# A one-core streaming encoder: the first stages in another order, the forget columns last

## The chip, the core and the metric

The kernel runs on one core of a Trainium2 chip, in float32 throughout. Time is device microseconds of one execution, as a median of several runs; the profile is one execution taken by the hardware profiler. The core's engines are TensorE (PE, with its weight loads as PEld), VectorE (DVE), ScalarE (ACT) and GpSimd (POOL); SyncE (SP) only issues DMAs. Every engine runs its own instructions strictly in order, and engines wait for each other on counting semaphores, so an instruction that waits holds back all that stands behind it on its engine.

## The reference

One layer for 256 new frames of one stream (prompt) and 16 frames each of 8 running streams (sample), 384 rows in all:

```
h  = rmsnorm(x, g_mix_pre)                         # 384 x 2048
p  = h @ w_in                                      # q, k, v (1024 each), f (16), u (1024), ga, gb (2048 each)
logf   = log_sigmoid(p_f + b_f);  c = cumsum(logf)  # over time; sample rows go on from cache_logf
a      = softmax(q.k/8 + c[t] - c[s], causal) @ v   # 16 heads of 64; sample rows also see 256 cached keys
pooled = trailing means over 2, 4, 8, 16 frames of u (one window per group of 256 columns) - u
m  = sigmoid(ga) * (a @ w_attn_up) + sigmoid(gb) * (pooled @ w_pool * pool_scale)
x  = x + rmsnorm(m @ w_out, g_mix_post);  h2 = rmsnorm(x, g_ffn_pre)
y  = x + rmsnorm(relu(h2 @ w_ff1)^2 @ w_ff2, g_ffn_post)
```

Outputs are y for both groups, the new k, v, logf and the last 15 rows of u.

## The kernel before

**Units.** Every weight comes in units of 512 KB (128 partitions x 1024 floats) through a ring of four buffers (`RING`). For unit u SP issues the load into `w_raw` once the low part of unit u-4 is made (`lo_ready`); ACT rounds it to `w_hi` once PE is done with unit u-4 (`unit_used`); DVE subtracts to get `w_lo`; PE runs hi x hi, hi x lo and lo x hi. ACT and DVE do this in `slot(n)`, which makes unit n+2 (`AHEAD`). A unit across all 384 rows is 24 matmuls of 384 columns, whatever its shape. The order of the units is a fixed numbering: `U_F` (2 units, forget columns), `U_U` (16, pool inputs), `U_POOL` (4, pool weights), `U_HP` (6 for each of 8 head pairs: two each for q, k, v), `U_GATE`, `U_OUT`, `U_FFN`. SP loads in that order, and each engine's program has its `slot` calls between its other work, so what an engine waits for ahead of a `slot` also holds back weights.

**First stage.** ACT squares each tile of x (128 rows, L870), DVE makes the reciprocal root of the mean (five small operations, L1200 to L1216) and scales the tile (L1223). When all three tiles are scaled PE transposes them column block by column block (L481, three tiles to one PSUM bank), ACT writes `ht_hi` with the gain `g_mix_pre` as scale (L879) and DVE writes `ht_lo` (L1233). The forget columns' matmuls run between the transposes. Then come the pool inputs, one group of 256 columns at a time in two PSUM banks, POOL's running sums (`windows`, L1679 and L1683), the pooled tile (`pool_lo`, L1314 to L1329), and the four pool units, whose results go to `brb` (ACT L925, DVE L1361).

**Forget values.** DVE works out `logf_t` in twelve dependent steps (`f_step`, L1280 to L1297). POOL then moves its sample part to `logf_all` (eight DMAs, L1660); DVE makes the running sum `ncs` (L1339, L1343); POOL stores that to DRAM (L1692). Later POOL loads the first head pair's cached keys (L1717), the bias rows from DRAM (L1724, L1731), masks them (L1735 to L1741), and loads the cached values (L1720). `logf_nat`, the transposed log forgets, goes to the output by two DMAs (L1696, L1697).

**Head pairs.** PE's `head_pair(hp)` runs the six units of pair hp with the attention of pair hp-1 between them: k and v turned back to rows and the prompt's scores after the first unit, the first cached keys turned (`cache_keys`, L595) after the second, and so on. In ACT's program the wait `act.wait_ge(nc_stored, 144)` stands ahead of `head_pair(U_HP + 6, 0, 1, 1, True)`, pair 1. On POOL `pool.wait_ge(logf_stored, 32)` stands ahead of the first `load_keys`.

Of the kernel before, what the change touches and what calls it, by code (L numbers as in the profile page):

```python
# [19 lines left out]
F32 = mybir.dt.float32  # L20
# [42 lines left out]
U_F = 0  # L63
U_U = U_F + 2
U_POOL = U_U + 4 * GROUPS
# [7 lines left out]
def streaming_encoder(nc, x_prompt, x_sample, cache_k, cache_v, cache_logf, state_pool,  # L73
# [54 lines left out]
    junk0 = place("junk0", [P, D], F32, BRB)  # L128
    u_new = place("u_new", [P, PC, BD * QS], F32, BRB)
# [26 lines left out]
    g_pre_t, pscale_t, g_fpre_t = (gains_t[:, n, :] for n in range(3))  # L156
# [70 lines left out]
    with ExitStack() as ctx:  # L227
# [33 lines left out]
        gain_psum, gain_ready = sem("gain_psum"), sem("gain_ready")  # L261
# [83 lines left out]
        def _(sp):  # L345
# [15 lines left out]
            sp.dma_start(gain_nat[:, 0, :], g_mix_pre.rearrange("o (k p) -> (o k) p", p=P)).then_inc(gains_landed, 16)  # L361
            sp.dma_start(gain_nat[:, 1, :], pool_scale.rearrange("o (k p) -> (o k) p", p=P)).then_inc(gains_landed, 16)
            sp.dma_start(gain_nat[:, 2, :], g_ffn_pre.rearrange("o (k p) -> (o k) p", p=P)).then_inc(gains_landed, 16)

            for n in range(2):
                load(U_F + n, 0, win(8 * n, 8, OFF_F, P), 8, P)
            for s, g in enumerate(ORDER):
                for n in range(4):
                    load(U_U + 4 * s + n, 0, win(4 * n, 4, OFF_U + 256 * g, 256), 4, 256)
# [53 lines left out]
        def _(pe):  # L423
# [46 lines left out]
            pe.wait_ge(pool_const, 1)  # L470
            pe.wait_ge(gains_landed, 48)
            for n in range(3):
                last = pe.transpose(ps[:, 0, n * KD:(n + 1) * KD], gain_nat[:, n, :], ident[0:KD, 0:KD])
            last.then_inc(gain_psum, 1)
            pe.wait_ge(xn_ready, TT)

            def turn_x(k):
                if k >= 6:
                    pe.wait_ge(ht_lo_ready, k - 5)
                for t in range(TT):  # L480
                    last = pe.transpose(ps[:, 2 + k % 6, t * P:(t + 1) * P],  # L481
                                        x_sb[:, t, k * P:(k + 1) * P], ident[:, :])
                last.then_inc(ht_psum, 1)


            for k in range(6):
                turn_x(k)
            for n in range(4):
                for k in range(6 + 4 * n, min(10 + 4 * n, KD)):
                    turn_x(k)  # L490
                pe.wait_ge(ht_lo_ready, 4 * n + 4)
                across(U_F + n // 2, 0, 0, 1, 8 * (n // 2), 8, ht_hi, ht_lo, KD - 1, (n % 2,))

# [1325 lines left out]
```

## Time and profile before

| | us |
|---|---|
| median of 3 runs (lowest, highest) | 1995.15 (1991.63, 1996.02) |
| span of the profiled execution, first to last instruction | 1988.1 |
| PE busy in it | 1927.2 (97%) |
| DVE, ACT, POOL busy | 843.4, 652.1, 191.3 |
| DMA moved | 268.68 MB, 135 GB/s |

The profiled execution has no other time of its own than its span of 1988.1 us; the median of the runs lies 7.05 us above that, which is what lies around the first and last instruction and the spread between runs. PE is busy in nearly every slice, so what matters is where it is not: the start, and the few places where it waits for another engine. Matmuls overlap in the records: one of 384 columns has a duration of about 0.34 us and the next starts 0.17 us after it. So a stretch of PE is read by starts, not by durations.

### The profile page before, as it was taken

The numbers are of one execution on the slowest core, as the hardware profiler recorded it, in microseconds if no ns is written. First come the engines' busy times: TensorE is split into PE (matmuls) and PEld (weight loads), VectorE is DVE, ScalarE is ACT, GpSimd is POOL, SyncE is SP. The second block draws the span as 40 slices with busy tenths as digits, with TensorE's granted clock in tenths as the row PEclk, the third lists the DMA queues.
The fourth block names the chain that finished last, engine by engine and source line by source line (L and its number), as shares of the span: only waits on it lengthen the run. The fifth ranks groups of instructions, "written<-read, shape, count | busy, mean of one in ns | idle before, by whom it ended". The sixth has DMA issues, their size and how long they took to land.

```text
span 1988.1 us, 27417 instructions
## 1 busy us (share of the span) xinstructions
PE 1927.2 (97%) x10576; PEld 1782.9 (90%) x10576; DVE 843.4 (42%) x1064; ACT 652.1 (33%) x896; POOL 191.3 (10%) x242
## 2 busy tenths in 40 slices
PE   5999999999999999996999999999999999999998
PEld 5999999889999998886989989899899898998996
DVE  6544444343433323336344443443444434434346
ACT  6334334343222323325323323223233232232332
POOL 0733333311110001001000000000000000000000
PEclk9999999999999999998999999999999999999999
DMA  9768889757787597332343443433434434334342
GB/s 172 150 145 184 188 174 122 199 133 132 104 135 134 114 85 253 128 126 83 122 144 116 138 128 114 139 115 124 141 115 137 128 113 140 117 123 140 116 136 98
DMA packets 231626, 268.68 MB, mean 135 GB/s; under 512 B 15314, under 2 KB 181426, under 8 KB 230545
## 3 DMA queue, kind: packets, MB, share of 16 engines
q1 hardware_dynamic: 216272, 235.98, 48.9%
q0 software_dynamic: 15296, 31.90, 5.3%
q8 instruction: 41, 0.67, 0.1%
q14 instruction: 17, 0.13, 0.0%
HBM read 260.69 MB, written 7.08 MB: 135 GB/s over the span
## 4 chain that ended last, share of the span: by engine, by line
PE 90%; DMA 7%; DVE 1%; ACT 1%; issue 0%; SPq 0%; DVEq 0%; ACTq 0%
PE ps L441 17%; PE ps L442 17%; PE ps L443 17%; PE ps L461 11%; PE ps L460 11%; PE ps L462 11%; DMA w_raw<-in_w_in_dram 7%; PE ps L595 1%; DVE w_lo L1183 1%; ACT w_hi L865 1%; PE ps L661 1%; PE ps L612 0%; PE ps L666 0%; PE ps L800 0%; PE ps L583 0%
## 5 line engine op out<-in xcount | busy, mean ns | idle before, releaser
L1183 DVE TENSOR_TENSOR w_lo<-w_raw,w_hi 128x1024 fp32r<-128x1024 f32 x438 | 543.1, 1264 | 573.8 <-ACT w_hi L865 573.6
L441 PE MATMUL ps<-ht_hi,w_hi 128*128 128x384 f32 x2064 | 697.6, 338 | 9.3 <-DVE w_lo L1183 7.6
L442 PE MATMUL ps<-ht_lo,w_hi 128*128 128x384 f32 x2064 | 691.0, 335 | 0.0
L443 PE MATMUL ps<-ht_hi,w_lo 128*128 128x384 f32 x2064 | 691.0, 335 | 0.0
L865 ACT CAST w_hi<-w_raw 128x1024 fp32r<-128x1024 f32 x438 | 450.3, 1049 | 655.1 <-PE ps L462 382.1
L441 PEld LDWEIGHTS ps<-ht_hi,w_hi 128*128 128x128 f32 x2064 | 388.3, 188 | 12.8 <-DVE w_lo L1183 8.9
L442 PEld LDWEIGHTS ps<-ht_lo,w_hi 128*128 128x128 f32 x2064 | 388.4, 188 | 0.5
L443 PEld LDWEIGHTS ps<-ht_hi,w_lo 128*128 128x128 f32 x2064 | 388.3, 188 | 0.0
L461 PE MATMUL ps<-w_lo,z_hi 128*128 128x512 f32 x768 | 302.6, 394 | 0.0
L460 PE MATMUL ps<-w_hi,z_hi 128*128 128x512 f32 x768 | 301.1, 392 | 1.0 <-DVE w_lo L1183 1.0
L462 PE MATMUL ps<-w_hi,z_lo 128*128 128x512 f32 x768 | 298.2, 388 | 0.0
L460 PEld LDWEIGHTS ps<-w_hi,z_hi 128*128 128x128 f32 x768 | 144.2, 188 | 34.7 <-DVE w_lo L1183 1.4
L462 PEld LDWEIGHTS ps<-w_hi,z_lo 128*128 128x128 f32 x768 | 144.2, 188 | 32.2
L461 PEld LDWEIGHTS ps<-w_lo,z_hi 128*128 128x128 f32 x768 | 144.4, 188 | 28.4
L1609 DVE TENSOR_TENSOR ybuf<-ps,ybuf 128x512 f32<-128x512 f32 x96 | 66.4, 692 | 138.7 <-PE ps L462 138.6
L1592 DVE TENSOR_TENSOR z_sq<-z_relu 128x768 f32<-128x768 f32 x32 | 30.7, 958 | 218.9 <-ACT z_relu L1151 218.9
L1151 ACT ACTIVATE z_relu<-ps 128x768 f32<-128x768 f32 x32 | 26.0, 814 | 232.1 <-PE ps L443 232.1
L461 PE MATMUL ps<-w_lo,mt_hi 128*128 128x512 f32 x192 | 75.7, 394 | 0.0
L460 PE MATMUL ps<-w_hi,mt_hi 128*128 128x512 f32 x192 | 75.3, 392 | 0.0
L462 PE MATMUL ps<-w_hi,mt_lo 128*128 128x512 f32 x192 | 74.5, 388 | 0.0
L460 PEld LDWEIGHTS ps<-w_hi,mt_hi 128*128 128x128 f32 x192 | 36.0, 188 | 8.4
L462 PEld LDWEIGHTS ps<-w_hi,mt_lo 128*128 128x128 f32 x192 | 36.0, 188 | 8.1
(226 smaller groups left out, 1125.6 us busy)
## 6 DMA issues: line engine op xcount, KB each, us to landing
w_raw<-in_w_ff_dram SPq DMA_DIRECT2D x256, 512.0 KB, 4.1
w_raw<-in_w_in_dram SPq DMA_DIRECT2D x130, 512.0 KB, 9.1
w_raw<-in_w_out_dram SPq DMA_DIRECT2D x32, 512.0 KB, 4.0
kc<-in_cache_k_dram POOLq DMA_DIRECT2D x8, 1024.0 KB, 11.5
vc<-in_cache_v_dram POOLq DMA_DIRECT2D x8, 1024.0 KB, 10.7
w_raw<-in_w_attn_up_dram SPq DMA_DIRECT2D x16, 512.0 KB, 5.8
bias_s<-ncs_dram POOLq DMA_DIRECT2D x64, 48.0 KB, 6.3
out_dram<-z_gain SPq DMA_DIRECT2D x6, 512.0 KB, 2.7
```

The costliest lines, as they stand in the source:

```text
L441: pe.matmul(out, wh[:, k, cols], x_hi[:, kk, :], start=(kk == 0), stop=False)
L442: pe.matmul(out, wh[:, k, cols], x_lo[:, kk, :], start=False, stop=False)
L443: last = pe.matmul(out, wl[:, k, cols], x_hi[:, kk, :], start=False, stop=(kk == k_last))
L460: pe.matmul(out, x_hi[:, kk, rows], wh[:, k, :], start=(kk == 0), stop=False)
L461: pe.matmul(out, x_hi[:, kk, rows], wl[:, k, :], start=False, stop=False)
L462: last = pe.matmul(out, x_lo[:, kk, rows], wh[:, k, :], start=False, stop=(kk == k_last))
L595: last = pe.transpose(ps[:, TP[x], n * P:(n + 1) * P], kc[:, tile, :], ident[:, :])
L865: nc.scalar.copy(w_hi[:, u % RING, :], w_raw[:, u % RING, :]).then_inc(hi_ready, 1)
L1151: nc.scalar.activation(z_relu[:, :, :], ps[:, b:b + 2, 0:T], ACT.Relu).then_inc(relu_ready, 1)
L1183: nc.vector.tensor_tensor(w_lo[:, u % RING, :], w_raw[:, u % RING, :], f32(w_hi[:, u % RING, :]), ALU.subtract).then_inc(lo_ready, 1)
L1592: nc.vector.tensor_tensor(z_sq[:, :, :], z_relu[:, :, :], z_relu[:, :, :], ALU.mult).then_inc(sq_ready, 1)
L1609: nc.vector.tensor_tensor(ybuf[:, t, cols], ps[:, bank, :], ybuf[:, t, cols], ALU.add).then_inc(o_added, 1)
```

## The change

It reorders the stages up to the second head pair.

- The gain row `g_mix_pre` comes as the first DMA, one row of 8 KB; PE spreads it over 128 partitions by four matmuls with a row of ones, DVE copies the result to `g_pre_r`, and the scaling of x multiplies by root and gain in one operation.
- A tile of x is transposed as soon as it is scaled (`turn_x(t)`, 16 transposes); `ht_hi` and `ht_lo` are written in pieces of 4 blocks x 128 rows.
- The pool inputs come first, in two sets of 512 columns (2 KB rows, 8 units each, four PSUM banks each); the two forget units stand behind them, ahead of the pool units.
- The twelve forget steps are spread between the pool units; the moves to `logf_all`, the running sum `ncs` and its store stand in the first head pair. The transposes of `logf_t` stand between pair 0 and pair 1, and the two stores of `logf_nat` behind POOL's first `load_values`. The wait for them moves from POOL to ACT, ahead of pair 1.
- POOL's first loads (pool state, cached log forgets, b_f) wait until x has landed. ACT loads its root table ahead of the first tile.

```diff
@@ (order of units)
-U_F = 0
-U_U = U_F + 2
-U_POOL = U_U + 4 * GROUPS
+U_U = 0
+U_F = U_U + 16
+U_POOL = U_F + 2
@@ (SP)
+            sp.dma_start(g_pre_1[:, :], g_mix_pre).then_inc(gpre_landed, 16)
...
+            def pool_inputs(g):
+                for q in range(8):
+                    load(U_U + 8 * g + q, 0, win(2 * q, 2, OFF_U + 512 * (1 - g), 512), 2, 512)
@@ (PE)
+            pe.wait_ge(ones_ready, 1)
+            pe.wait_ge(gpre_landed, 16)
+            for n in range(4):
+                pe.matmul(ps[:, 4 + n, :], ones[0:1, 0:P], g_pre_1[:, 512 * n:512 * n + 512],
+                          start=True, stop=True).then_inc(gpre_psum, 1)
+
+            def turn_x(t):
+                pe.wait_ge(xn_ready, t + 1)
+                for g in range(4):
+                    if t == 1:
+                        pe.wait_ge(gpre_ready, g + 1)
+                    elif t == 2:
+                        pe.wait_ge(ht_lo_ready, g + 1)
...
+            pe.wait_ge(ht_lo_ready, 8)
+            for q in range(8):
+                if q % 2 == 0:
+                    pe.wait_ge(ht_lo_ready, 8 + q // 2 + 1)
+                across(U_U + q, 0, 4, 4, 2 * q, 2, ht_hi, ht_lo, KD - 1)
...
@@ (PE, between head pair 0 and 1)
+            pe.wait_ge(f_dve, 12)
+            for t in range(TT):
+                last = pe.transpose(ps[:, 4, t * H:(t + 1) * H], logf_t[:, t * P:(t + 1) * P], ident[0:H, 0:H])
+            last.then_inc(fnat_psum, 1)
+            pe.wait_ge(fnat_saved, 1)
             head_pair(U_HP + 6, 0, 1, 1, True)
@@ (ACT, between head pair 0 and 1)
             act.wait_ge(pool_stored, 144)
             act.wait_ge(nc_stored, 144)
+            act.wait_ge(logf_stored, 32)
             head_pair(U_HP + 6, 0, 1, 1, True)
@@ (DVE)
+            def normed_x(t):
...
+                nc.vector.scalar_tensor_tensor(out=x_sb[:, t, :], in0=x_sb[:, t, :], scalar=rstd[:, 0, t:t + 1],
+                                               in1=g_pre_r[:, :], op0=ALU.mult, op1=ALU.mult).then_inc(xn_ready, 1)
...
+            for t in range(TT):
+                normed_x(t)
+            for g in range(4):
+                turned_lo(0, g)
             slot(-2, 0)
+            for g in range(4):
+                turned_lo(1, g)
+            turned_lo(2, 0)
             slot(-1, 0)
@@ (POOL, ahead of the first load_keys)
             pool.wait_ge(nc_stored, 144)
-            pool.wait_ge(logf_stored, 32)
@@ (POOL)
             load_keys(0)
             load_bias(0)
             load_values(0)
+            pool.wait_ge(fnat_saved, 1)
+            pool.dma_start(lfp_v, logf_nat[:, 0:2, :]).then_inc(logf_stored, 16)
+            pool.dma_start(lfs_v, logf_nat[:, 2, :]).then_inc(logf_stored, 16)
```

What stands in a row on POOL before, from the last pool store to the first head pair's loads (the stores of `logf_nat` stand well ahead of this, between two windows):

```order
L1704 DMA out_dram<-u_nat 15x1024 x8
L1710 MEMSET qp_112 128x512 [waits pool_stored,unit_used]
...
L1717 DMA kc<-in_cache_k_dram 128x16x128 [waits dve_const,logf_stored,nc_stored]
L1724 DMA bias_p<-ncp_dram 128x512
L1731 DMA bias_s<-ncs_dram 32x1x384 x8
L1735 AFFINE_SELECT bias_122<-bias_p 128x256 [waits bias_landed]
L1738 AFFINE_SELECT bias_p<-bias_p 128x2x128
L1741 TENSOR_TENSOR bias_s<-bias_s,mask_new 128x2x128
L1720 DMA vc<-in_cache_v_dram 128x16x128
```

And with the change, on POOL at the same place:

```order
L1764 DMA out_dram<-u_nat 15x1024 x8
L1768 DMA logf_all<-logf_t 16x16 [waits f_dve]
L1768 DMA logf_all<-logf_t 16x16 x7
...
L1782 DMA ncs_dram<-ncs 8x2x384 [waits ncs_ready]
L1782 DMA ncs_dram<-ncs 8x2x384 x7
L1787 DMA kc<-in_cache_k_dram 128x16x128 [waits dve_const,nc_stored]
...
L1805 AFFINE_SELECT bias_124<-bias_p 128x256 [waits bias_landed]
...
L1790 DMA vc<-in_cache_v_dram 128x16x128
L1831 DMA out_dram<-logf_nat 128x2x16 [waits fnat_saved]
L1832 DMA out_dram<-logf_nat 128x16
```

The moves to `logf_all` and the stores of `ncs` now stand ahead of the first load of cached keys, and the stores of `logf_nat` last of all.

On ACT at the start of pair 1, before (the cast is that of the pair's third unit):

```order
L1000 COPY vt<-ps 128x384 [waits unit_used]
L865 CAST w_hi<-w_raw 128x1024 [waits raw_landed2,unit_used,nc_stored,pool_stored]
L933 COPY v_nat<-ps 128x384 [waits tp_full1]
L941 ACT_TABLE_LOAD
L941 ACTIVATE s_p,esum<-s_p,nmx 128x128 [waits nmx_ready]
```

And with the change:

```order
L1041 COPY vt<-ps 128x384 [waits unit_used]
L885 CAST w_hi<-w_raw 128x1024 [waits raw_landed2,logf_stored,unit_used,nc_stored,pool_stored]
L974 COPY v_nat<-ps 128x384 [waits tp_full1]
L982 ACT_TABLE_LOAD
L982 ACTIVATE s_p,esum<-s_p,nmx 128x128 [waits nmx_ready]
```

The cast has one semaphore more to wait for, `logf_stored`.

On DVE with the change, from the third pool unit's result to the second unit of pair 0 (before, the two results of the last pool unit were followed by `L1183 TENSOR_TENSOR w_lo` four times and no forget step):

```order
L1407 COPY un_p<-ps 16x512 [waits unat_psum] x2
L1411 COPY u_nat<-ps 128x512 [waits unat_psum] x2
L1225 TENSOR_TENSOR w_lo<-w_raw,w_hi 128x1024 [waits hi_ready]
L1385 TENSOR_SCALAR brb<-ps,gains_t 128x384 [waits brb_psum]
L1385 TENSOR_SCALAR brb<-ps,gains_t 128x384 [waits unit_used]
L1414 TENSOR_TENSOR f_abs<-f_abs,f_exp 16x384
L1416 TENSOR_TENSOR f_abs<-f_abs,f_log 16x384 [waits f_act,f_dve]
...
L1421 SCALAR_TENSOR_TENSOR ncp<-ones,logf_t 16x256 [waits f_dve]
L1225 TENSOR_TENSOR w_lo<-w_raw,w_hi 128x1024 [waits hi_ready] x2
L1542 SCALAR_TENSOR_TENSOR ncs<-ones,logf_all 128x272 [waits aux_saved,logf_new_in]
```

The last five forget steps and both running sums now stand behind the last pool result and inside pair 0.

## Rows read from the trace of the kernel before

**Rows 1.** The page: span, and the busy time of PE and others.

```profile
span 1988.1 us, 27417 instructions
PE 1927.2 (97%) x10576; PEld 1782.9 (90%) x10576; DVE 843.4 (42%) x1064; ACT 652.1 (33%) x896; POOL 191.3 (10%) x242
```

**Rows 2.** Busy time in stretches, window ends first, then PE, PEld, DVE, ACT, POOL, granted clock, DMA share, GB/s.

```profile
20.00:40.00 20.00, 19.42 (x118) 18.28 (x119) 16.42 (x41) 12.25 (x21) 0.00 (x0) 1.00 1.02 88
...
120.00:140.00 20.00, 18.87 (x109) 18.58 (x108) 9.04 (x12) 7.18 (x11) 10.35 (x20) 1.00 0.60 151
```

**Rows 3.** The chain that ended last: start us, us, what.

```profile
24.68 2.12 PE ps L481 x12
...
28.92 1.31 PE ps L481 x12
...
123.72 1.13 issue
124.84 0.41 PE ps L441
155.33 0.87 PE ps L583 x4
160.38 0.88 PE ps L595 x8
```

**Rows 4.** Timeline of the start: start us, us, engine, what, idle before.

```profile
7.88 0.19 ACT L870 ACTIVATION_READ_ACCUMULATOR junk<-x_sb 128x1 f32 x1
12.70 0.15 DVE L1200 TENSOR_SCALAR var<-ssq 128x1 f32<-128x1 f32 x1 [0.96 <-ACT junk L870]
13.96 1.29 DVE L1223 TENSOR_SCALAR x_sb<-x_sb,rstd 128x2048 f32<-128x2048 f32 x1
20.21 4.10 PE L481 MATMUL ps<-ident,x_sb 128*128 128x128 f32 x18 [3.42 <-DVE x_sb L1223]
```

**Rows 5.** Groups by line and shape on DVE.

```profile
L1560 DVE SCALAR_TENSOR_TENSOR xres<-ybuf,rstd,xres 128x1024 f32<-128x1024 f32 x6 | 7.3, 1278 | 0.0
L1609 DVE TENSOR_TENSOR ybuf<-ps,ybuf 128x512 f32<-128x512 f32 x96 | 66.4, 692 | 138.7 <-PE ps L462 138.6
```

**Rows 6.** Timeline of DVE: forget steps, and the running sum.

```profile
48.51 0.54 DVE L1291 TENSOR_TENSOR f_abs<-f_abs,f_exp 16x384 f32<-16x384 f32 x1
50.82 0.55 DVE L1297 TENSOR_TENSOR logf_t<-f_neg,f_abs 16x384 f32<-16x384 f32 x1
63.74 1.07 DVE L1339 TENSOR_TENSOR_SCAN ncs<-ones,logf_all 128x272 f32<-128x272 f32 x1 [3.78 <-DMA logf_all<-logf_t]
64.85 2.17 DVE L1343 COPY ncs<-ncs 128x16 f32<-128x16 f32 x7
```

**Rows 7.** Timeline of POOL.

```profile
51.66 3.89 POOL L1660 DMA_DIRECT2D logf_all<-logf_t  x8 [45.84 <-DVE logf_t L1297]
68.43 4.52 POOL L1692 DMA_DIRECT2D ncs_dram<-ncs  x8
82.36 0.76 POOL L1696 DMA_DIRECT2D out_dram<-logf_nat  x1
135.62 1.23 POOL L1717 DMA_DIRECT2D kc<-in_cache_k_dram  x1
151.05 1.20 POOL L1720 DMA_DIRECT2D vc<-in_cache_v_dram  x1
```

**Rows 8.** DMA issues from 0 to 130 us: KB each, median us to landing.

```profile
ncs_dram<-ncs POOLq DMA_DIRECT2D x8, 24.0 KB, 2.6
logf_all<-logf_t POOLq DMA_DIRECT2D x8, 1.0 KB, 3.7
out_dram<-un_p POOLq DMA_DIRECT2D x1, 60.0 KB, 2.2
out_dram<-logf_nat POOLq DMA_DIRECT2D x1, 16.0 KB, 2.5
```

**Rows 9.** The tile vc: its DMA's us from issue to landing.

```profile
DMA to landing us min/median/max: 7.2/10.1/13.8
```

More of the change, by code:

```diff
@@ new lines, in _ @@
+            pe.wait_ge(gpre_landed, 16)
[9 more added lines that the diff above has]
+                        pe.wait_ge(ht_lo_ready, g + 1)
+                    for c in range(4):
+                        k = 4 * g + c
+                        last = pe.transpose(ps[:, 4 * (t % 2) + g, c * P:(c + 1) * P],
+                                            x_sb[:, t, k * P:(k + 1) * P], ident[:, :])
+                    last.then_inc(ht_psum, 1)
@@ L523, in _ @@
+            pe.wait_ge(hist_saved, 2)
+            pe.wait_ge(aux_saved, 2)
+            for q in range(8):
+                across(U_U + 8 + q, 0, 0, 4, 2 * q, 2, ht_hi, ht_lo, KD - 1)
+            pe.wait_ge(u_saved, 2)
+            for n in range(2):
+                across(U_F + n, 0, 7, 1, 8 * n, 8, ht_hi, ht_lo, KD - 1)
             for s, g in enumerate(ORDER):
@@ L865, in slot, with square_x @@
                 nc.scalar.copy(w_hi[:, u % RING, :], w_raw[:, u % RING, :]).then_inc(hi_ready, 1)
-            for t in range(TT):
+            act.wait_ge(ones_ready, 1)
+            nc.scalar.activation(root_warm[:, :], ones[:, 0:TT], ACT.Sqrt)
+            def square_x(t):
                 act.wait_ge(x_landed[t], 16)
@@ new lines, in _, with f_step @@
+            for q in range(8):
+                slot(U_U + 8 + q, 0)
+                if q == 3:
+                    pool_lo(0, ORDER[0])
+                elif q == 6:
+                    pool_lo(1, ORDER[1])
+            slot(U_F, 0)
+            slot(U_F + 1, 0)
+            dve.wait_ge(unit_used, U_F + 2)
+            dve.wait_ge(bf_landed, 16)
+            steps = [0]
+            def f_step(ins):
+                steps[0] += 1
+                ins.then_inc(f_dve, 1)
+                dve.wait_ge(f_dve, steps[0])
@@ L1485, in head_pair, with new_forgets @@
                     out_sample(a)
-            head_pair(U_HP, 0, 0, 0, False)
+            def new_forgets():
+                dve.wait_ge(logf_new_in, 128)
+                dve.wait_ge(aux_saved, 1)
+                nc.vector.tensor_tensor_scan(ncs[:, 0:PAST + QS], ones[:, :], logf_all[:, :], 0.0,
+                                             ALU.mult, ALU.subtract).then_inc(ncs_ready, 1)
+                dve.wait_ge(ncs_ready, 1)
+                for b in range(1, BD):
+                    last = nc.vector.tensor_copy(ncs[:, PAST + QS * b:PAST + QS * (b + 1)],
+                                                 ncs[:, PAST:PAST + QS])
+                last.then_inc(ncs_ready, 1)
+            slot(U_HP, 0)
+            slot(U_HP + 1, 0)
+            new_forgets()
+            slot(U_HP + 2, 0)
+            slot(U_HP + 3, 0)
+            keys(0, 0)
+            slot(U_HP + 4, 0)
+            slot(U_HP + 5, 0)
+            dve.wait_ge(fnat_psum, 1)
+            nc.vector.tensor_copy(logf_nat[:, :, :].rearrange("p t h -> p (t h)"),
+                                  ps[:, 4, 0:TT * H]).then_inc(fnat_saved, 1)
             head_pair(U_HP + 6, 0, 1, 1, True)
@@ L1712, in _ @@
             last.then_inc(q_zero, 1)
+            pool.wait_ge(ncs_ready, 2)
+            for b in range(BD):
+                pool.dma_start(ncs_dram[:, b, :, :],
+                               ncs[H * b:H * (b + 1), :]).then_inc(nc_stored, 16)
             pool.wait_ge(nc_stored, 144)
-            pool.wait_ge(logf_stored, 32)
             def load_keys(a):
```

326 lines of the change are left out of this document (148 added, 178 removed).

## The prediction

> **What bounds the kernel now.** I read the page first: PE is busy 1927.2 of 1988.1 us [rows 1], so a change that only moves work can win or lose only where PE stands still. The stretches place these spots in the part that is changed [rows 2]: PE works 19.42 us of 20 between 20 and 40 us, and 18.87 between 120 and 140. The chain of waits names them [rows 3]: PE does not start before x has been scaled, loses a little while its transposes wait for `ht_lo`, then runs without a break up to 123.72, where 1.13 us pass until the first head pair (start 124.84; called H below). After that PE is unbroken again up to the key transposes L595 at 160.38, which is H + 35.5. A unit takes PE 4.18 us (156.20, the end of L583, to 160.38) [rows 3]. So before, PE's clock is the clock of the kernel, and DVE, ACT and POOL are hidden. The question for each moved step is whether it still is.
>
> **Clock of the start.** PE's first 18 transposes take 4.10 us after 3.42 us of idling, 0.228 each; later twelve take 1.31 us, 0.109 each [rows 3, 4]. That is the lower (1.2 GHz) and the upper (2.4 GHz) level, and the first stretch at the lower level cost 4.10 - 18 x 0.109 = 2.1 us. I take 2.1 us as the price of each start from a longer standstill, 0 as its other bound. The granted clock column shows 1.00 there all the same [rows 2], so for this the spacing is what to read.
>
> **The start with the change.** The gain row lands at about 3.4 us: the first issue at 1.0 and 0.2 to 0.5 more, then 2.2 us as the nearest small DMA [rows 8]. Two float32 matmuls of 256 columns take 0.87 us [rows 3], so four of 512 take 3.5 us at the upper level and 7.0 at the lower; mixed, they end near 9.5, and the copy of the last piece (0.69 as a 512-column row [rows 5]) makes it 10.2 (7.6 to 11.1). Before, the first tile's squares were ready at 8.07 [rows 4]; they now wait for DVE, in whose program all four copies stand first. From there each tile takes 1.26 us of small steps (12.70 to 13.96 [rows 4]) and the scaling. That is now scalar_tensor_tensor, which takes 1.278 us for 1024 columns [rows 5], so 2.5 for 2048, where the old one took 1.29 [rows 4]. Three tiles, 3.7 us each, chained since ACT's root and DVE's scaling alternate: 10.2 + 11.1 = 21.3. Only then does DVE turn to `ht_lo`: nine pieces of 512 columns at 0.6 to 0.69 and one weight unit of about 1.2 stand ahead of PE's first matmul: 28 us. Before, matmuls began at 26.8, with 18 transposes still to come (18 x 0.109 = 2.0 us), all of which are done now. PE will have idled some 4 us, so the 2.1 us of the lower level come on top: +1.2 - 2.0 + 2.1 = **+1.3 us** (-2.8 to +2.5). The squares of three tiles no longer compete with POOL's loads, but x was not what the third tile waited for in the new order: DVE's chain is. The 2 KB rows save nothing on the path either, since PE had no wait for weights after 26.8.
>
> **Pool inputs and pool units.** The matmuls are the same number, in sets of 8 units; `hist_saved` and `aux_saved` have a whole unit (4.18 us) to hide their copies, and POOL's sums for the first two groups have 8 units. The last two groups are late: their pooling stands behind both forget units and three forget steps (0.55 each [rows 6]) on DVE, and the pooled tile, its high part, a weight unit on ACT and the first `brb` follow one after the other. I lay that at 5.5 to 6 us after the forget units, where PE has one pool unit (4.2) to do: a wait of about 1.3 us, and 0.5 more at the third unit, where the reciprocal stands ahead: **+1.8** (0 to +3). At the end DVE has the reciprocal, the four copies and the weight unit in a row ahead of the last two `brb`, which now start about 1.9 us later relative to PE: **+1.9** (0 to +3). So H comes at 124.84 + 5.0.
>
> **The forget values behind H.** Five forget steps take 51.37 - 48.51 = 2.9 us [rows 6]: H + 2.9. POOL's eight moves start 0.3 later and issue for 3.9 [rows 7]: H + 7.1. Before, DVE saw the last one 8.2 us after the last issue (55.54 to 63.74 [rows 6, 7]); the median is 3.7 [rows 8]. I take 5: H + 12.1. Sum and copies, 63.74 to 67.02: H + 15.4. The weight unit that DVE makes next must be there at H + 4 x 4.18 = 16.7; 1.2 us for it just fits. At 8.2 instead of 5 PE would wait 3 us. Call it **0** (0 to +3).
>
> **The key loads, and the wait moved to ACT.** POOL stores `ncs` (4.5 us of issue [rows 7], landing 2.6 [rows 8]; the queue is busy, so 4): H + 23.9. Then come keys, bias and masks up to the load of values, 15.4 us in the trace (135.62 to 151.05 [rows 7]): H + 39.3. Before, this was reached at H + 26.2. Behind the 1.2 us issue of vc come the two stores of `logf_nat`, 1.3 us of issue; their own landing is 2.5 us [rows 8], which makes H + 44.3. The megabyte of vc, issued just ahead of them, lands 7.2 to 13.8 us after its issue [rows 9]: H + 46.5 to 53. SP's loads are stopped by then (the ring is full), so I take 8 us: H + 47.3. No row here shows a small store behind a large load, so 44.3 and 53 stay as the ends, and I stand nearer to vc's own landing, since the stores are issued right behind it on the same queue.
>
> The Trainium skill (DMA: Bandwidth & Descriptors, Queues, rings and completion order) says that each DMA engine consumes the descriptors of one ring in the order in which they stand there. By it the stores cannot end before vc has, so the case of H + 44.3 falls away and the wait is 3 us longer than with the store's own 2.5 us; the rule speaks against the change.
>
> ACT waits for those two stores ahead of the third unit of pair 1. Behind the wait stand that unit's `w_hi`, `v_nat` and the exponentials; DVE waits for the `w_hi` with `keys_back` behind it; PE waits for `keys_back` at its key transposes. PE gets there at H + 35.5 and, with the round trip through `logf_nat` between the pairs (three transposes, a small copy, two handovers: **+0.6**, 0.3 to 1.0), at H + 36.1. After the stores land, ACT's cast (1.05), DVE's unit (1.2) and copy (0.6) make 3 us: H + 50.3. Wait: **+14.2 us** (8.6 with the logf moves at 3.7 and all small landings at their least; 19.6 with 8.2, 6 and 11). PE has then stood long enough to begin at the lower level: **+2.1** (0 to 2.1). Even without the moved wait the bias alone would come at about H + 38.7, 3 us late.
>
> **Sum.** 1.3 + 1.8 + 1.9 + 0 + 0.6 + 14.2 + 2.1 = +21.9 us on a span of 1988.1, so 2010. From pair 2 on the order is the old one and PE-bound, so nothing gives it back. On the median: 1995.15 + 22 = **2017 us**.
>
> **Rivals.**
> - *The wait on ACT is short.* It would be if the stores landed by H + 33; each of six steps would have to run 2 us shorter than its row. Then the bias (3 us), the pools and the start are left: +3 to +10, 2003. For it: DMA landings vary by a factor of three in these rows. Chance 0.09.
> - *Faster.* The start is the one place that can win. If DVE's scaling cost 1.29 as before (-3.7) and the gain row were ready at 8.1 (-2.1), with no lower level (-2.1), the start would be -6.6 and, with the pool gaps hidden, the kernel wins if also the stores land by H + 33: 1990. It decides at a start of -6 us and ACT's wait under 1 us. Against it: the 1024-column row [rows 5] and six steps in line. Chance 0.03, and 0.03 for an even result within 0.2%.
> - *Weights become the bound.* Between 20 and 40 us DMA moved 88 GB/s at a share of 1.02 [rows 2], while PE takes 0.524 MB per 4.18 us, 125 GB/s. The forget units hid that before (they were in the ring already). If the slow stretch lasts as long in the new order, with pool inputs needed at once, 6.0 us per unit against 4.18 over some five units costs 9 us more: 2026. Against it: four units are landed before PE begins, and 2 KB rows are larger. Chance 0.08.
> - The forecast: 0.77.
>
> 0.2% (4 us) is about what can be told from no change. **Range**: forecast from +11 to +31, with the low end of the start and wait bounds not all together: 2006 to 2027; it leaves out half of the short-wait case, both of the even and faster ones, and some of the weight case: about 0.2. Chances: faster 0.03, same 0.03, slower 0.94.
>
> **What would show it.** Right: a PE gap of 9 to 20 us in pair 1 at the key transposes, ended by DVE's `k_nat`, with ACT idle until the `logf_nat` stores land; the stores landing behind vc; first matmul at 26 to 29 us; H at 127 to 133; scaling at 2.5 us. Wrong: H before 124 us, or `logf_nat` landing within 33 us of H, or gaps of PE on `w_lo` fed by late DMAs in the pool inputs.

## The result

The changed kernel takes 2017.34 us (median of 4 runs, 2014.89 to 2023.37) against 1994.18 us (4 runs, 1991.63 to 1996.02) of the kernel before, run beside it: ratio 1.0118, interval 1.0101 to 1.0136, slower by 1.2%. The forecast was 2017. The profiled execution of the changed kernel took 2015.59 us, with a span of 2013.6: 25.5 us more than the span of before [rows 1].

Two lines of the changed kernel's page, to be read beside [rows 1], and four stretches, to be read beside [rows 2] (columns as there; the granted clock stands right behind the busy times of the five engines):

```profile
span 2013.6 us, 27430 instructions
PE 1939.3 (96%) x10583; PEld 1789.6 (89%) x10583; DVE 847.0 (42%) x1063; ACT 649.3 (32%) x892; POOL 190.8 (9%) x243
```

```profile
20.00:40.00 20.00, 14.30 (x77) 13.65 (x78) 18.65 (x38) 9.93 (x15) 0.00 (x0) 0.91 0.79 159
120.00:140.00 20.00, 16.66 (x86) 16.05 (x85) 15.19 (x20) 5.67 (x10) 10.37 (x22) 0.91 0.70 142
...
160.00:180.00 20.00, 7.75 (x48) 7.29 (x46) 0.00 (x0) 0.00 (x0) 8.10 (x14) 0.77 0.53 140
180.00:200.00 20.00, 15.90 (x98) 14.87 (x99) 11.37 (x29) 11.15 (x26) 4.25 (x6) 0.80 0.76 96
```

PE is busy 12.1 us longer although it does the same matmuls (and seven instructions more): part of the loss is not standing still but working at the lower clock level. The granted clock is 0.91, 0.91, 0.77 and 0.80 in these stretches, and 1.00 in the same four of the kernel before. The 0.77 belongs to the standstill itself: PE does nothing after 167.75 us, and the granted clock is 1.00 from 166 to 170, 0.62 from 170 to 174 and 0.50 from 174 to 184. Between 160 and 180 us ACT and DVE do nothing at all. The eight longest things that PE waited for from 0 to 220 us (us in total, times, longest):

```profile
PE ps L609 <- DVE k_nat L1429: 16.4, 1, 16.4
PE ps L492 <- DVE x_sb L1270: 4.5, 1, 4.5
PE ps L448 <- DVE ht_lo L1275: 3.5, 1, 3.5
PE ps L480 <- DMA g_pre<-in_g_mix_pre_dram: 2.9, 1, 2.9
PE ps L448 <- DVE brb L1385: 2.7, 1, 2.7
PE ps L492 <- DVE ht_lo L1275: 2.2, 1, 2.2
PE ps L552 <- ACT brb L966: 1.4, 1, 1.4
PE ps L552 <- DVE brb L1385: 0.6, 1, 0.6
```

One stop, at the key transposes (L609 now, L595 before), is most of it. The chain of waits leads to it (start us, us, what):

```profile
10.06 0.70 DVE g_pre_r L1263
...
19.08 2.35 DVE x_sb L1270
...
28.06 0.66 PE ps L448
28.72 0.32 PE ps L449
```

```profile
132.75 3.39 POOL logf_all L1768 x7
136.14 8.12 DMA logf_all<-logf_t
...
144.29 0.74 DVE ncs L1542
...
149.84 7.51 DMA ncs_dram<-ncs
...
157.63 1.20 POOL kc L1787
...
163.52 8.63 DMA bias_s<-ncs_dram
...
174.97 0.72 POOL out_dram L1831
175.70 5.34 DMA out_dram<-logf_nat
...
181.18 1.05 ACT w_hi L885
```

```profile
183.40 0.56 DVE k_nat L1429
184.10 1.94 PE ps L609 x8
186.04 0.32 PE ps L448
...
221.62 0.87 PE ps L609 x8
```

The first piece is the start: the gain row's matmuls end at 10.06, three scalings of 2.35 us follow, and units begin at 28.06. The second is the forget chain: four transfers one after the other (the moves to `logf_all`, the stores of `ncs`, the bias rows, and at the end the two `logf_nat` stores that ACT waits for), each landing 5 to 9 us after its issue. The third shows PE restarting: eight transposes take 1.94 us where they take 0.87 one pair later, and the matmul behind them 0.32 (0.18 at the upper level). The first head pair now starts at 129.78 (H; before 124.84), also at the lower level:

```profile
129.78 0.50 PE L448 MATMUL ps<-ht_hi,w_hi 128*128 128x384 f32 x1 [2.75 <-DVE brb L1385]
...
133.50 0.34 PE L448 MATMUL ps<-ht_hi,w_hi 128*128 128x384 f32 x1
```

A good measure for all runs below is when pair 2 reaches its key transposes: 195.84 before, 221.62 after, 25.8 us later. That is the whole difference of the spans; from there on nothing is lost or won by the change. The times scatter more than this mark, because near the fifth pair PE stops for 3 to 10 us in every profile, of before too (3.9 us there, 4.7 after, at the mixing of the cached values), in a stretch where weights land up to some 30 us after their issue. Since the kernel before has that stop too, I don't count it as the change's; what sets its length was not tried.

The mark scatters as well, and less. Six of the profiles below and above run the same code up to H, and their H lies between 129.72 and 131.04 us. The profile of the kernel before and that of "The wait alone", alike that far too, reach the transposes of the pool state at 37.14 and 38.29. So a difference of two marks below about 1.3 us can be chance, unless the trace shows where it comes from.

### The profile page after: what moved, and what is told of

It reads as the page before. It is cut to its first block, busy times and chain, and to the rows that moved or that the text cites. A ratio compares the mean times of both kernels' runs of the same rounds, so it can differ in the third digit from the quotient of the medians.

```text
span 2013.6 us, 27430 instructions
## 1 busy us (share of the span) xinstructions
PE 1939.3 (96%) x10583; PEld 1789.6 (89%) x10583; DVE 847.0 (42%) x1063; ACT 649.3 (32%) x892; POOL 190.8 (9%) x243
## 4 chain that ended last, share of the span: by engine, by line
PE 85%; DMA 8%; DVE 3%; ACT 1%; POOL 1%; issue 1%; DVEq 0%; ACTq 0%; SPq 0%; POOLq 0%
PE ps L448 16%; PE ps L450 16%; PE ps L449 16%; PE ps L468 11%; PE ps L467 11%; PE ps L469 11%; DMA w_raw<-in_w_in_dram 7%; DVE w_lo L1225 1%; PE ps L609 1%; ACT w_hi L885 1%; PE ps L675 0%; DMA bias_s<-ncs_dram 0%; DMA logf_all<-logf_t 0%; DMA ncs_dram<-ncs 0%; PE ps L480 0%
```

## The experiments

"Mark" is the start of pair 2's key transposes less 195.84 us. It was +25.8 for the changed kernel.

**The wait moved on ACT.** The changed kernel; the wait for the stores of `logf_nat` stands one pair later. (`logf_nat` lies under the part of `at_hi` that pair 7 writes.)

```diff
             act.wait_ge(nc_stored, 144)
-            act.wait_ge(logf_stored, 32)
             head_pair(U_HP + 6, 0, 1, 1, True)
+            act.wait_ge(logf_stored, 32)
```

> The changed kernel, with one wait moved: ACT waits for the two logf_nat stores behind pair 1 instead of ahead of it. Main theory (two waits lie over each other in pair 1: ACT's for the stores, which ended at H + 51, and DVE's for the bias, which ends at H + 44): the key transposes are reached without the 16.4 us stop, DVE then holds PE one unit later for the bias (PE is there near H + 41, bias 44 plus two to four DVE steps), a stop of 5 to 7 us. Net 8 to 12 us faster than the changed kernel: 2005 to 2009 us. Rival 1, the stop is the bias's and ACT's wait was only named in its place: 0 to 3 us faster, 2014 to 2017. Rival 2, ACT's wait is the whole of it and the bias is hidden: 16 us and more faster, 2001 or less.

Measured: 2011.38 us, ratio 1.0072 (1.0055 to 1.0089), mark +19.6. By the mark and by the medians 6 us came back, less than the 8 to 12 expected, and the time lies above the 2005 to 2009. The ratios say 9 us (1.0072 for 1.0118, since the kernel before took 1996.28 beside this run), with intervals that hold both. PE's waits in pair 1:

```profile
PE ps L622 <- DVE kts L1466: 4.2, 1, 4.2
...
PE ps L609 <- DMA kc<-in_cache_k_dram: 3.4, 1, 3.4
```

The stop of 16.4 us fell to 7.6 us in two pieces, each followed by a restart at the lower level. The bias was expected; that the keys themselves are late (issued at 157.94, landed 13.1 us later) was not: the wait on ACT had covered two others. Neither rival holds.

**The order on the queue.** The changed kernel; stores ahead of the load of vc.

```diff
             load_bias(0)
-            load_values(0)
             pool.wait_ge(fnat_saved, 1)
             pool.dma_start(lfp_v, logf_nat[:, 0:2, :]).then_inc(logf_stored, 16)
             pool.dma_start(lfs_v, logf_nat[:, 2, :]).then_inc(logf_stored, 16)
+            load_values(0)
```

> The changed kernel, with POOL issuing the two logf_nat stores directly ahead of the load of vc instead of directly behind it; ACT's wait stays. Main theory (descriptors are taken in their order, so the stores waited for vc): issued near H + 44 and landed 2.5 us after their issue instead of 5.3 and, with 1.2 us of the issue of vc gone, PE resumes 4 us earlier: gap about 12.5, time 2013. Rival (5.3 us is what a small store takes here whatever stands ahead of it): landing again near 5.3 us after issue, only the 1.2 us gained, time 2016.

Measured: 2017.61 us, ratio 1.0110 (1.0091 to 1.0130), mark +23.0, stop 13.2 us. The tile `logf_nat` in the changed kernel, then here:

```profile
L1832 POOL DMA_DIRECT2D out_dram<-logf_nat x1: 590/590/590, 175.7 to 175.7; - x1
...
DMA to landing us min/median/max: 5.3/5.4/5.5
```

```profile
L1831 POOL DMA_DIRECT2D out_dram<-logf_nat x1: 593/593/593, 176.4 to 176.4; - x1
DMA to landing us min/median/max: 1.7/1.9/2.0
```

The same two stores land 1.7 to 2.0 us after their issue with the megabyte behind them, and 5.3 to 5.5 with it ahead. The order alone does that. The gain at the mark is 2.8 us, with the bias masked 1.9 us later than in the changed kernel; without that it would be 4.7, against the 4 expected. The times don't show it: the expected 2013 was missed by 4.6 us, and 2017.61 can't be told from 2017.34. The profiled run stopped 2.1 us longer in the later pair; for the others no trace says why.

**The wait alone.** The kernel before, with the stores behind vc and the wait on ACT.

```diff
-            pool.wait_ge(fnat_saved, 1)
-            pool.dma_start(lfp_v, logf_nat[:, 0:2, :]).then_inc(logf_stored, 16)
-            pool.dma_start(lfs_v, logf_nat[:, 2, :]).then_inc(logf_stored, 16)
...
-            pool.wait_ge(logf_stored, 32)
...
             load_values(0)
+            pool.wait_ge(fnat_saved, 1)
+            pool.dma_start(lfp_v, logf_nat[:, 0:2, :]).then_inc(logf_stored, 16)
+            pool.dma_start(lfs_v, logf_nat[:, 2, :]).then_inc(logf_stored, 16)
...
+            act.wait_ge(logf_stored, 32)
             head_pair(U_HP + 6, 0, 1, 1, True)
```

> The kernel before, with the stores of logf_nat issued behind the load of vc of pair 0 and ACT waiting for them ahead of pair 1, as the changed kernel does; everything else as before. Main theory (the wait costs only as the forget values come late): vc is issued at 151, the stores land at 157.5 to 159, cast, weight unit and copy make 160.5 to 162 against PE at 160.4, so a stop of 0 to 2 us: 1994 to 1996.5. Rival (the wait by itself is what costs, through the landing behind vc): a stop of 5 us and more with a start at the lower clock level, 2000 or more.

Measured: 2006.03 us, ratio 1.0049 (1.0033 to 1.0066), mark +9.5. The rival holds. The chain:

```profile
153.94 10.82 DMA out_dram<-logf_nat
164.91 1.05 ACT w_hi L865
...
167.82 1.94 PE ps L595 x8
```

The second store took 10.8 us behind vc, which here landed 12.4 us after its issue at 152.0 (6.9 us in the changed kernel). PE stood 6.3 us and restarted low; another 1.1 us of the mark is the start that ran longer in this profile. My theory had taken the landing of the changed kernel, 5.3 to 5.5 us, as if it were a constant, but it goes with vc's landing. Ahead of vc's issue the DMA engines moved 258 GB/s here (148 to 152 us) and 7 GB/s in the changed kernel (170 to 174 us), where the ring had long been full; that this is why vc landed later is likely, but was not tried by itself. So the wait costs by itself, with nothing late.

**Forget columns first again.** The changed kernel with its start and its 2 KB rows, forget units 0 and 1, and everything that hangs on the forget values in its old place.

```diff
-U_U = 0
-U_F = U_U + 16
-U_POOL = U_F + 2
+U_F = 0
+U_U = 2
+U_POOL = U_U + 16
```

> The changed kernel with the forget columns first again: two forget units, then the pool inputs in 2 KB rows, forget values, ncs and logf_nat done and stored during the pool inputs as before, no wait on ACT. What stays of the change: the start (gain row inside the scaling, tile by tile transposes) and the 2 KB rows in two sets of 8 units. Main theory: the late forget values are all of the loss behind H, and what stays costs what the trace of the changed kernel shows ahead of H (129.7 - 124.8 = 4.9 us) less what late forget units held up there: H at 126 to 130, no gap over 1 us at the key transposes, 1995 to 1999. Rival 1: the start and the sets of 8 cost the full 4.9 and more, 2000 or more. Rival 2: the start is ahead by itself, since all 48 transposes are done when the first matmul starts: 1991 to 1993.

Measured: 2005.29 us, ratio 1.0038 (1.0023 to 1.0053), mark +10.6, first head pair at 135.45. Rival 1 holds, with more than I gave it: H is 5.7 us later than in the changed kernel. The waits between 100 and 130 us:

```profile
PE ps L555 <- ACT brb L964: 2.7, 1, 2.7
PE ps L555 <- ACT u_s L922: 2.2, 1, 2.2
```

With pool inputs in sets of 8 units, two groups are pooled at the end, and in the changed kernel the two forget units hide that. Here they don't: PE stands 2.2 us for the banks, and 2.7 us for `brb` one unit later, and then the lower level comes:

```profile
112.00:116.00 4.00, 3.44 (x20) 3.12 (x18) 1.43 (x6) 0.21 (x1) 3.57 (x7) 1.00 0.05 14
...
120.00:124.00 4.00, 4.00 (x16) 3.94 (x15) 3.07 (x9) 2.28 (x4) 0.00 (x0) 0.61 0.82 108
```

DVE also had a weight unit to make before the second piece of `ht_lo` (units start at 29.81). So "forget columns last" buys cover for the pooling and pays with the forget chain. It is the sets of 8 units, which came with the 2 KB rows, that need the cover: with one group at a time, as before and in the next experiment, PE has no such wait.

**The start alone.** The kernel before with the new start and nothing else of the change (the parts of the change up to the first `across`, and the two other gains copied together with `logf_all`).

```diff
-            for k in range(6):
-                turn_x(k)
-            for n in range(4):
-                for k in range(6 + 4 * n, min(10 + 4 * n, KD)):
-                    turn_x(k)
-                pe.wait_ge(ht_lo_ready, 4 * n + 4)
+            for t in range(TT):
+                turn_x(t)
+            for n in range(4):
+                pe.wait_ge(ht_lo_ready, 8 + n + 1)
                 across(U_F + n // 2, 0, 0, 1, 8 * (n // 2), 8, ht_hi, ht_lo, KD - 1, (n % 2,))
```

> The kernel before with only the new start of the change (gain row by four matmuls and inside the scaling, transposes tile by tile); forget columns first, units, pools and stores as before. Main theory (the start alone costs little, the rest came from the order behind it): first matmul of a unit near 28.5, four short pieces at the lower clock level, first head pair at 125 to 128 (before 124.84), no gap over 1 us behind it, 1995 to 1999 us. Rival (the start is the gain of the change, as 48 transposes are done by then): first head pair at 122 to 124, 1991 to 1994.

Measured: 1996.36 us, ratio 1.0000 (0.9990 to 1.0009), first head pair at 126.58, mark +1.7, no gap behind it. The start costs 1.7 us at the mark, hardly more than the scatter of 1.3, and the times can't tell it from nothing.

**A quicker start.** As the one before, with the gain row broadcast by one transfer and the norm steps of tiles 1 and 2 joined.

```diff
-            pe.wait_ge(gpre_landed, 16)
-            for n in range(4):
-                pe.matmul(ps[:, 4 + n, :], ones[0:1, 0:P], g_pre_1[:, 512 * n:512 * n + 512], ...)
...
+            pool.dma_start(g_pre_r[:, :], g_mix_pre.broadcast_to([P, D])).then_inc(gpre_landed, 16)
...
+                elif t == 1:
+                    dve.wait_ge(ssq_ready[0], 3)
+                    norm_var(0, 1, 3)
+                    norm_rstd(0, 1, 3, 2)
```

> As e5_start_only, with two waits of the start taken out: the gain row comes as one broadcast transfer on POOL's queue instead of four matmuls and copies, and the small norm steps of tiles 1 and 2 are done together. Main theory (the chain over the gain row at 10.1 and three alternations of ACT and DVE sets the start): scaling of tile 0 begins near 9.5 instead of 12.0, tiles 1 and 2 follow without small steps between, first matmul of a unit 3 us earlier than in e5_start_only, and the time 3 us lower, 1991 to 1995. Rival (the transfer of 1 MB delays x by as much, or the third tile's squares are what is late): within 1 us of e5_start_only.

Measured: 1997.38 us, ratio 1.0014 (1.0004 to 1.0025), mark +1.4. The rival holds: with the new megabyte in flight the third tile of x lands at 13.5 us instead of 11.6, and DVE waits for its squares instead (the lines below). Units begin at 28.65, 0.8 us later than in the start alone; that the mark is no worse comes from the clock, which is at the upper level from the first matmul there.

```profile
1.92 11.60 DMA x_sb<-in_x_sample_dram
...
13.54 2.01 ACT junk L876 x2
```

**Joined norms only.** The gain row by matmuls again; ACT squares tiles 0 and 1, takes the first root, squares tile 2, takes the others.

```diff
-            for t in range(TT):
-                square_x(t)
+            square_x(0)
+            square_x(1)
+            root_x(1, 0, 1)
+            square_x(2)
+            root_x(2, 1, 3)
```

> As e5_start_only, with only the second edit of e6_start_quick: the gain row comes by matmuls as in the change, but the norm steps of tiles 1 and 2 are done together and ACT squares ahead of the roots. In e6_start_quick x came last at 13.5 behind the megabyte of the gain row. Main theory (DVE's chain sets the start): x is in place by 9.5, the third scaling ends 0.8 to 1.2 us earlier than in e5_start_only (21.3), the first head pair near 125.6, time 0 to 1 us below e5_start_only, 1995 to 1997: not to be told apart by the times, only by the trace. Rival (another chain is as long, so DVE's order does not matter): third scaling ends within 0.3 us of before.

Measured: 1995.65 us, ratio 1.0008 (0.9999 to 1.0017), first head pair at 125.97, mark +1.1. The last scaling ends at 20.26, 1.1 us earlier than in the start alone, and units begin at 26.83 instead of 27.9. But only 0.6 us reaches the head pair, no more than scatter: the matmuls run at 0.32 us each up to 32.1 us instead of 31.4. How long that lasts is not the start's doing alone (see the run with the copies on ACT below).

**Keys earlier.** As the first experiment, with the keys of pair 0 ahead of POOL's wait for `ncs`.

```diff
+            load_keys(0)
             pool.wait_ge(ncs_ready, 2)
...
-            load_keys(0)
             load_bias(0)
```

> As e1_wait_late (the changed kernel, ACT's wait behind pair 1), with POOL loading the keys of pair 0 ahead of its wait for ncs instead of behind the stores. In e1_wait_late PE stood 3.4 us for the keys (landed 13.6 us after their issue at 158) and 4.2 us for DVE behind the bias. Main theory: keys landed long before PE asks, the 3.4 us and the restart at the lower level go; the bias stays and its stop grows to 5 to 8 us, as PE gets there sooner while the bias comes 1 us earlier at most: 2 to 3 us below e1_wait_late, 2007 to 2010. Rival 1 (the stop for the bias takes up all of it): 2010 to 2012. Rival 2 (the stores of ncs queue behind the megabyte of keys and all comes later): 2013 or more.

Measured: 2011.92 us (2006.77 to 2012.52), ratio 1.0084 (1.0069 to 1.0099), mark +16.9. The stop for the keys is gone, that for DVE behind the bias grew from 4.2 to 7.2 us, and the `ncs` stores, now behind a megabyte, landed later:

```profile
PE ps L622 <- DVE kts L1466: 7.2, 1, 7.2
```

```profile
150.89 9.38 DMA ncs_dram<-ncs
```

By the mark this is the main theory, 2.7 us below the first experiment; by the times (2011.38 and 2011.92) the two are equal, and this profile is of the fastest of its runs, so the gain is shown in the trace alone. Rival 2's mechanism is there too (9.4 us instead of 7.5), at 1.9 us.

**PE kept busy.** The changed kernel; matmuls that nobody reads, ahead of the wait for the keys in pair 1.

```diff
                 if half == 0:
+                    if fill[0]:
+                        fill[0] = False
+                        for n in range(22):
+                            pe.matmul(ps[:, S[2], 0:T], ident[:, :], kt[0][:, :], start=True, stop=True)
                     pe.wait_ge(kc_landed, a * 16 + 16)
```

> The changed kernel with 22 matmuls of float32 (384 columns) whose result nobody reads, run by PE where it stands 16.4 us at the key transposes of pair 1. Main theory (after a standstill PE works some 4 us at the lower level): with PE busy up to 1 or 2 us before k_nat arrives, the eight transposes take 0.87 us instead of 1.94 and the matmuls behind them 0.18 us each from the first; pair 2 and all behind it come 2 us earlier, 2013 to 2016 us against 2017. Rival (the lower level there has another cause): the transposes take 1.9 us again, same time as the changed kernel.

Measured: 2020.22 us, ratio 1.0122 (1.0107 to 1.0137), mark +25.6. A stop of 2.0 us was left. The transposes took 1.06 us, but then the lower level came for eleven matmuls:

```profile
184.21 1.06 PE ps L613 x8
...
186.07 0.32 PE ps L448
```

```diff
-                        for n in range(22):
+                        for n in range(25):
```

> As e8_filler, with 25 matmuls instead of 22, so that PE works until k_nat arrives. In e8_filler a stop of 2.0 us was left, the transposes took 1.06 us and eleven matmuls behind them 0.32 us each: the lower level came all the same. Main theory (the stop alone brings the lower level, short as it was): with less than 0.5 us of stop the transposes take 0.87 us and the matmuls 0.18 us each. Rival (it is the light work ahead of it, or the transposes themselves): matmuls of 0.32 us behind the transposes again.

Measured: 2018.99 us (2 runs), ratio 1.0124 (1.0106 to 1.0143), mark +26.4. The stop is 0.4 us. The eight transposes start at 185.52 and the first matmul behind them 0.82 us later, the following ones start every 0.17 or 0.18 us, and the granted clock is 1.00 from 180 to 200 us, where the changed kernel has 0.80:

```profile
184.83 0.55 DVE k_nat L1433
180.00:200.00 20.00, 18.77 (x111) 14.95 (x111) 11.28 (x29) 10.49 (x23) 3.72 (x5) 1.00 0.75 102
```

So the standstill is the cause of the lower level here. The time did not fall, for a reason that I had left out: in that stop DVE and ACT are late by as much, and with PE at full speed it waits for them (`kts`, 0.8 us) in place of its clock. From the first key transpose of pair 1 to that of pair 2 it takes 36.8 us here (185.52 to 222.28), 37.5 in the changed kernel and 35.5 before (160.38 [rows 3] to 195.84); and here the stores came 1.4 us later anyway, as H did by 1.3. Buying back the clock is worth 0.8 us of its 2.1.

**The end of the pool units.** As "Keys earlier", with the copies of `un_p` and `u_nat` on ACT, behind its two pieces of `brb` of the third unit.

```diff
-                dve.wait_ge(unat_psum, n + 1)
-                nc.vector.tensor_copy(un_p[:, 512 * n:512 * n + 512],
+                        act.wait_ge(unat_psum, n + 1)
+                        nc.scalar.copy(un_p[:, 512 * n:512 * n + 512],
...
```

> As e7_keys_early, with the four copies of un_p and u_nat at the end of the pool units done by ACT instead of DVE (1.96 us of DVE's row). Main theory (DVE's row of reciprocal, copies and weight unit holds the last brb, and PE's wait of 2.8 us ahead of the first head pair is followed by the lower level): the wait shrinks to 0.5 to 1.2 us, the first head pair starts 2 us earlier and is at the upper level at once, the forget values follow 2 us earlier: 2 to 4 us below e7_keys_early. Rival (ACT's copies come later than DVE's did, and the head pair waits for them): no gain or a loss of 1 us.

Measured: 2009.07 us, ratio 1.0061 (1.0040 to 1.0083), mark +16.2. The stop ahead of the first head pair fell from 2.8 to 0.8 us, as expected, and PE went on at the upper level. The first head pair comes at 129.21, not 2 us earlier but 0.6, since this run lost 1.3 us more at the start, where the lower level lasted from 28.0 to 33.9 us instead of to 31.0. And the `logf_all` moves landed 11.0 us after the last issue, and DVE, which waits for them ahead of its next weight unit, held PE in the middle of pair 0:

```profile
135.57 11.00 DMA logf_all<-logf_t
...
148.00 1.14 DVE w_lo L1233
...
150.48 0.32 PE ps L450
```

That is a stop of 3.2 us with a restart at the lower level: the wait that the prediction priced at 0 with a bound of 3. So of the 2.0 us of stop and 1.8 us of lower level won ahead of and behind H, 0.8 is left at the mark, which is within its scatter. The times are 2.9 us below "Keys earlier", as expected, but the intervals of the two ratios overlap.

**Forget columns in the middle.** The changed kernel with the forget units behind the sixth unit of pool inputs, their values and stores done during the second set, no wait on ACT, and `brb` of the first pool unit taken ahead of the third group's high part.

```diff
-U_F = U_U + 16
-U_POOL = U_F + 2
+U_F = 6
+U_POOL = 18
...
+                if q == 6:
+                    for n in range(2):
+                        across(U_F + n, 0, 3, 1, 8 * n, 8, ht_hi, ht_lo, KD - 1)
```

> The changed kernel with the two forget units inside the first set of pool inputs (behind its sixth unit), the forget values, ncs and logf_nat done and stored during the second set, no wait on ACT, and ACT and DVE taking brb of the first pool unit ahead of the third group's high part (in e4_forgets_first that order held PE 2.7 us). Main theory (the place of the forget columns trades the chain behind H against cover for the pooling: either the pool tail or the forget chain is bare): PE waits 2.2 us for the banks ahead of the first pool unit, as in e4_forgets_first, 0 to 2 us at the third, restarts at the lower level; first head pair at 126 to 130, nothing behind it; 1995 to 2000 us. Rival 1 (pool tail as bare as in e4_forgets_first): first head pair at 131 or later, 2001 and more. Rival 2 (rows of 2 KB and the start are a gain once nothing is late): first head pair before 124, 1993 or less.

Measured: 2001.29 us, ratio 1.0027 (1.0018 to 1.0037), first head pair at 130.48, mark +7.2, no stop behind the head pair. Between the main theory and rival 1: of the pool tail the 2.5 us for the banks stay, the 2.7 us for `brb` shrink to 0.3, and DVE's row at the end holds PE 1.9 us, with the lower level behind it (not behind the 2.5 us). This is the best form of the changed order that I found, and still 5 us behind the kernel before. No version here beats that one.

## Why the prediction was right

By the mark, with what the prediction's terms came to:

| term | predicted | measured |
|---|---|---|
| start | +1.3 | +1.7 (126.58 - 124.84, start alone) |
| pool units and their end | +1.8 + 1.9 | +3.2 (129.78 - 126.58) |
| lower level behind H | none | +1.8 |
| round trip through `logf_nat` | +0.6 | +0.6 |
| stop at the key transposes | +14.2 | +16.4 |
| lower level behind it | +2.1 | +2.1 (37.52 - 35.46) |
| sum | +21.9 | +25.8 |

- *The start.* Each step is there: gain row at 10.8 with its last copy and scalings of 2.35 us (taken 10.2 and 2.5), units from 28.06 (taken 28). Squares were ready at 8.4, so the row did gate them. The lower level at the start was priced at 2.1 us and cost 1.4: nine matmuls in 2.98 us instead of 1.57.
- *Pool units.* Gaps of 1.4 and 0.6 us were taken as 1.3 and 0.5. The last gap is 2.7 us where the kernel before had 1.1, so 1.6 more; 1.9 was taken. "The end of the pool units" shows its cause, DVE's row of copies.
- *What was left out.* Behind the stop of 2.7 us ahead of H came the lower level. From H to PE's arrival at the key transposes it takes 37.9 us (184.10 - 16.4 - 129.78) against 35.5 before; less the round trip that is 1.8 us (twelve matmuls in 3.72 us instead of 2.1 are 1.6 of it). The prediction counted two such restarts, the start and the long stop; this was a third.
- *The stop.* In us behind H, predicted and measured: last forget step 2.9 and 2.7, `logf_all` landed 12.1 and 14.5, `ncs` done 15.4 and 15.9, `ncs` stored 23.9 and 27.6, vc issued 39.3 and 44.0, stores landed 47.3 and 51.3, PE resumed 50.3 and 54.3. The landings were too short (counted from the end of the issues, 7.6 for 5 and 7.0 for 4; the round of keys, bias and masks 1.0 more), the scan with its copies too long (1.4 for 3.3). As PE also arrived 1.8 us later than predicted, the stop is 2.2 us longer, not 4.
- *The landing of `logf_all`.* DVE waits for the last of eight moves. The 5 us were chosen between the median of the eight (3.7 [rows 8]) and the 8.2 of the last one [rows 6, 7], though only the last one counts. It landed alike in both kernels (the 8.7 and 8.1 below are counted from its issue), so this term was misread and not made longer by the new place. First before, then with the change:

```profile
DMA to landing us min/median/max: 1.5/3.7/8.7
```

```profile
DMA to landing us min/median/max: 2.7/4.6/8.1
```

- *The store behind vc.* The choice between 44.3 and 53 was right, and the second experiment shows the mechanism. The Trainium skill (DMA: Bandwidth & Descriptors, Queues, rings and completion order) has each DMA engine consume a ring's descriptors in order; by that rule the two landings differ by what vc has left to move, and the traces agree in the main: 1.7 to 2.0 us ahead of vc, 5.3 to 10.8 behind it. But the prediction concluded from it that the stores cannot end before vc has, which is more than the rule says, and it did not hold: in "The wait alone" the first store, of 16 KB, landed 7.4 us after its issue at 153.2, 3.8 us before vc. Only the second, of 8 KB, landed behind vc there, and ACT waits for both.
- *Rivals.* "The wait on ACT is short" fell by 18 us: the stores landed at H + 51, not H + 33. "Weights become the bound" fell: no wait for weights stands ahead of H. "Faster" asked for a start of -6 us; it was +1.7.
- *The forecast of 2017 against 2017.34* is nearer than the terms deserve, which is luck: they add to 4 us less than the span grew. The medians differ by 23.2 us and the spans by 25.5; the interval of the ratio (20 to 27 us) holds both, and the forecast was added to 1995.15.

Of the 25.8 us, taking the wait off ACT gives 6.2 back, bringing the keys forward 2.7 more, the copies 0.8, and taking the forget values forward altogether brings the mark to +7.2. What is left is the start and the pool tail. Not settled: why the eight stores of `ncs` land 1.9 to 3.6 us after their issue before and up to 7.5 us with the change, and why the last move of `logf_all` took 11.0 us in one run and 4.4 to 9.1 in the others. With the change both share the stretch with the weights of the head pairs; that this is the cause was not tried.

## What to carry to other kernels

A chain that is moved behind its cover costs its whole length: count every landing in it, and take each from a stretch as busy as the one it moves into: the last of the `ncs` stores landed 2.0 us after its issue in its early place and 7.5 in its new one. Where an engine waits for several transfers, take the last to land and not the median: for `logf_all` that was 8.7 us against 3.7. A wait that only guards a buffer belongs directly ahead of the instruction that overwrites the buffer, and a small store that someone waits for belongs ahead of a big load on its queue. When the longest wait is taken out, expect the next ones under it at once: here the removal of 16.4 us showed 3.4 for the keys and 4.2 for the bias.

## What was not expected of the hardware

- Short stops cost clock as well, but not by their length alone. The lower level (matmuls of 0.32 us instead of 0.18, for 3 to 5 us, 1 to 2.2 us lost) came behind stops of 1.9, 2.0, 2.7, 3.2 and 16.4 us, and not always at once: behind the same stop of 2.75 us ahead of H, in the same code, it came with the first matmul in two profiles and 1.5 us after PE had resumed in a third; behind stops of 0.4, 0.8, 1.1 and 1.4 us it did not come, nor behind one of 2.2 (forget columns first) and one of 2.5 us (forget columns in the middle), both with PE busy and without a gap for 70 us before. Nor did it come behind the 3.4 us ahead of the first unit in "A quicker start", where the other new starts stop 3.5 us and have it. What decides between 1.9 and 3.5 us was not tried.
- How long the lower level lasts is not fixed: with units from 28.04 us it ended at 31.0 in one run and, with units from 28.05 and the same work ahead of them, at 33.9 in another. That is 1.3 us of difference by itself.
- Transposes do run at the upper level: eight take 0.87 us in pair 2 and 1.94 behind the stop. The Trainium skill (TensorE: Matmul & The Clock Gate, Part 4: PE-mode transpose) states that the full clock does not engage for transposes; by it the 1.94 us would be their usual time. For these float32 transposes behind other matmuls the trace does not agree: 0.109 us each. What a stretch of transposes alone would do is not shown here.
- A load of 1 MB of cached keys or values landed 6.9 to 23.9 us after its issue in these runs, and a stop near pair 5, in a stretch where weights take up to some 30 us to land, is in all profiles, of before too. Its length (3.2 to 9.9 us) is what makes the times scatter by more than the marks.
